# The input norm taken into the first head's projections, its fetches split by block

### What is the reference?

```python
h  = rmsnorm(x, g_mix_norm)          # x * rsqrt(mean(x^2) + eps) * g
z  = h @ w_in                        # all heads' q, k, v, retention q, k, v, gates
qa, ka = rmsnorm per 64 columns;  qr, kr = rotary(...)
o_a = softmax(q1 k1) v - lam * softmax(q2 k2) v     # chunk-causal, cache for the streams
o_r = retention(qr, kr, vr)          # decayed running state
x  = x + (sig(g_a) * o_a + sig(g_r) * o_r) @ w_o
x  = x + SwiGLU(rmsnorm(x));  x = x + sig(rmsnorm(x) @ w_ple_gate) * (p @ w_ple)
```

### What was edited?

The norm stage is gone. Its work becomes a set of items of head 0. H(n) (`turn_normed`) is the transposing of one block: H(2u+2) (oth) and H(2u+3) (own) stand in step u between the projections, for step u+1; H(0) and H(1) stand ahead of everything and H(32) (own block 16) in step 15. Its followers are SQ (`block_scale_x`: Square, Ln, Exp on ACT, 6 us ahead of H's end), HB (`normalise_x`: scaling on DVE, 3 us ahead) and HE (eviction straight into the slot of hT, by ACT for oth, `evict_normed`, and by DVE for own, `evict_own`). Head 0's projections wait for these evictions and fetch nothing; SP stores each slot to hT_scr for the other heads. The lambdas and the wait for the constants become an item K0 (`constants` on DVE, with the same work as before), 5 us into the planned order. H has weight 0 in the merge.

x blocks (ring of 5), hb (ring of 4) and the small vectors lie in parts of mixT that belong to later heads, the gain in KcT. H uses one bank of scores and one of sums, so that up to H(30) the scores have two banks and up to H(32) the sums have one. POOL asks for head 0's weights at the kernel's start. Head 1's weights are loaded at steps 8 to 14 of head 0, the first cache pieces at steps 15 and 16, after all 33 normalisations. Fetches are one DMA per block, two steps ahead, and k_own of the step before stands ahead of them.

```diff
     part("O", 0, 1)
+    if u < SAMP - 1:
+        items.append((("H", 2 * u + 2), 1024))
...
     part("X", 0, 1, 2, 3)
+    if u < SAMP:
+        items.append((("H", 2 * u + 3 if u < SAMP - 1 else 2 * SAMP), 1024))
...
+    fill = [(("H", n), 1024, 0) for n in range(2)]
...
+          "H": (("HE", 0.3), ("HB", -3.0), ("SQ", -6.0))}
...
+    order.append((5.0 * US, ("K0",)))
...
+def banks_of_scores():
...
+        b = SCORE_BANKS[n % 2] if place["S", *tile] < place["H", 2 * SAMP - 2] else SCORE_BANKS[n % 3]
...
+def banks_of_sums():
...
+        b = SUM_BANKS[0] if place[first] < place["H", 2 * SAMP] else SUM_BANKS[n % 2]
...
+TURN_BANKS = (SCORE_BANKS[2], SUM_BANKS[1])
+NX, NB = 5, 4
...
-def norm_phase(st, nc, sem, sb, psum, ident, epsT, x_own, x_oth, g_mix, c_ident, hT_scr, **_):
...
         def sync_engine(e):
-            def fetch_hT(u):
+            def fetch_hT(u, j):
+                t = u % NOWN
+                if NOWN <= u < NSTEP and (j == 0 or t < SAMP):
...
+                    q.wait_ge(scr_out[j][t % HT_SLOTS], 16 * (t // HT_SLOTS + 1))
+                    v = u - HT_SLOTS if j == 0 or (u - HT_SLOTS) % NOWN < SAMP else u - HT_SLOTS - 1
+                    q.wait_ge(proj_filled, fill_no("O" if j else "Y", *divmod(v, NOWN)) + 1)
+                    e.dma_start(out=hT[:, u % HT_SLOTS, j, :, :], in_=hT_scr[2 * t + j].rearrange("p (k c) -> p k c", k=8)).then_inc(
+                        ht_in[j][u % HT_SLOTS], 16)
+            def load_x(n):
+                if n <= 2 * SAMP:
+                    t, j = h_step(n)
+                    q.wait_ge(hb_done, n - NX + 1)
+                    e.dma_start(out=xt[:, n % NX, :], in_=(x_oth if j else x_own)[t * 128:(t + 1) * 128, :]).then_inc(xt_in[n % NX], 16)
+            def store_hT(t, j):
+                if j == 0 and t <= SAMP or t < SAMP:
+                    q.wait_ge((h_own, h_oth)[j], t + 1)
+                    e.dma_start(out=hT_scr[2 * t + j], in_=hT[:, t % HT_SLOTS, j, :, :].rearrange("p k c -> p (k c)")).then_inc(
+                        scr_out[j][t % HT_SLOTS], 16)
+            load_x(0)
+            e.dma_start(out=ident_f, in_=c_ident).then_inc(id_in, 16)
+            e.dma_start(out=gvec, in_=bc_rows(g_mix.tensor, 0, D)).then_inc(gm_in, 16)
+            for n in range(1, NX):
+                load_x(n)
...
+            load_x(NX)
+            load_x(NX + 1)
+            store_hT(0, 1)
+            store_hT(0, 0)
             for u in range(NSTEP):
+                if u < NOWN:
+                    load_x(2 * u + NX + 2)
+                    store_hT(u + 1, 1)
+                    load_x(2 * u + NX + 3)
+                    store_hT(u + 1, 0)
-                if 1 <= u < NSTEP - HT_SLOTS + 1:
-                    fetch_hT(u + HT_SLOTS - 1)
+                if u:
+                    write_keys(u - 1)
+                fetch_hT(u + HT_SLOTS, 1)
...
-                q.wait_ge(kf_done, u + 1)
-                e.dma_start(out=k_own[tok, h * 128:(h + 1) * 128], in_=kf[:, u % 2, :]).then_inc(k_out[u % 2], 16)
+                fetch_hT(u + HT_SLOTS, 0)
                 q.wait_ge(proj_drained, fill_no("Y", h, t) + 1)
...
             def project(kind, h, t, p):
-                    q.wait_ge(ht_in[u % HT_SLOTS], 16 * (u // HT_SLOTS + 1))
+                    if h == 0:
+                        q.wait_ge(h_oth if kind == "O" else h_own, u + 1)
+                    else:
+                        q.wait_ge(ht_in[kind == "O"][u % HT_SLOTS], 16 * FETCHED[kind == "O", u])
+            def turn_normed(n):
+                t, j = h_step(n)
+                q.wait_ge(hb_done, n + 1)
+                q.wait_ge((h_own, h_oth)[j], t)
+                for kt in range(8):
+                    mm = e.transpose(out=h_bank(n)[:, kt * 128:(kt + 1) * 128], in_=hb[:, n % NB, kt * 128:(kt + 1) * 128],
+                                     identity=ident[:, :])
+                mm.then_inc(h_filled, 1)
...
             def scores(kind, h, i, g):
-                q.wait_ge(exp_done, n - len(SCORE_BANKS) + 1)
+                if previous is not None:
+                    q.wait_ge(exp_done, previous + 1)
+                elif b == TURN_BANKS[0]:
+                    q.wait_ge(h_oth, SAMP)
...
+            def block_scale_x(n):
...
+                q.wait_ge(xt_in[n % NX], 16 * (n // NX + 1))
+                q.wait_ge(h_filled, n - NB + 1)
+                q.wait_ge(hb_done, n - NX + 1)
+                e.activation(out=hb[:, n % NB, :], in_=xt[:, n % NX, :], func=AF.Square, accum_out=ssq[:, k]).then_inc(sx_done, 1)
...
+            def evict_normed(n):
...
+                q.wait_ge(h_filled, n + 1)
+                q.wait_ge(scr_out[j][t % HT_SLOTS], 16 * (t // HT_SLOTS))
+                e.activation(out=hT[:, t % HT_SLOTS, j, :, :], in_=h_bank(n).rearrange("p (k c) -> p k c", k=8), func=AF.Copy).then_inc(
+                    (h_own, h_oth)[j], 1)
...
+            def normalise_x(n):
...
+                e.scalar_tensor_tensor(out=hb[:, n % NB, :], in0=xt[:, k, :], scalar=rsq[:, k:k + 1], in1=gvec, op0=ALU.mult,
+                                       op1=ALU.mult).then_inc(hb_done, 1)
+            def evict_own(n):
...
+                e.tensor_copy(out=hT[:, t % HT_SLOTS, 0, :, :], in_=h_bank(n).rearrange("p (k c) -> p k c", k=8)).then_inc(h_own, 1)
+            def constants():
+                q.wait_ge(consts_in, 16 * 15)
...
         def gpsimd_engine(e):
-                    if 2 <= t < 10 and t % 2 == 0 and h < NH - 1:
-                        load_weights(h + 1, t - 2)
+                    t0 = 2 if h else 8
+                    if t0 <= t < t0 + 8 and t % 2 == 0 and h < NH - 1:
+                        load_weights(h + 1, t - t0)
-                    if h == 0 and t in (11, 13):
-                        load_cache((t - 11) // 2)
+                    if h == 0 and t >= SAMP - 1:
+                        q.wait_ge(hb_done, 2 * SAMP + 1)
+                        load_cache(t - SAMP + 1)
```

More of the change, by code:

```diff
@@ L239, in fill_no, with fetch_counts @@
     return 50 * h + 3 * t + "OXY".index(kind)
+def fetch_counts(first):
+    return {(other, u): sum(1 for v in range(u % HT_SLOTS, u + 1, HT_SLOTS) if v >= first and not (other and v % NOWN == SAMP))
+            for other in (False, True) for u in range(NSTEP)}
+FETCHED = fetch_counts(NOWN)
+def banks_of_scores():
+    place, last = {item: n for n, item in enumerate(TENSOR)}, {}
+    out = []
+    for n, tile in enumerate(sorted(TILE, key=TILE.get)):
+        b = SCORE_BANKS[n % 2] if place["S", *tile] < place["H", 2 * SAMP - 2] else SCORE_BANKS[n % 3]
+        out.append((b, last.get(b)))
+        last[b] = n
+    return out
+def banks_of_sums():
+    place, last, out = {item: n for n, item in enumerate(TENSOR)}, {}, {}
+    for end, n in sorted(BLOCK_END.items(), key=lambda x: x[1]):
+        first = ("V", "P", *end[1:], 0) if len(end) == 3 else ("V", "C", end[1], end[3], 0)
+        b = SUM_BANKS[0] if place[first] < place["H", 2 * SAMP] else SUM_BANKS[n % 2]
+        out[end] = (b, last.get(b, 0))
+        last[b] = n
+    return out
+SCORES, SUMS = banks_of_scores(), banks_of_sums()
+TURN_BANKS = (SCORE_BANKS[2], SUM_BANKS[1])
+NX, NB = 5, 4
+OWN_BY_SCALAR = 0
 GA_RING, R_RING, Q_RING = 12, 11, 11
@@ L556, in sums_bank, with h_bank, h_step @@
     def sums_bank(end):
-        return SUM_BANKS[(BLOCK_END[end] - 1) % len(SUM_BANKS)]
+        return SUMS[end][0]
+    def h_bank(n):
+        return bank(TURN_BANKS[0 if n % 2 == 0 and n < 2 * SAMP else 1]).bitcast(BF16)
+    def h_step(n):
+        return (n // 2, 0 if n == 2 * SAMP or n % 2 else 1)
     last_tile = {}
@@ L715, in weigh @@
                 if g == 0:
-                    q.wait_ge(oa_drained, BLOCK_END[end] - len(SUM_BANKS))
+                    q.wait_ge(oa_drained, SUMS[end][1])
+                    if ob == TURN_BANKS[1]:
+                        q.wait_ge(h_own, NOWN)
                     q.wait_ge(vr_done, 17 * h + (i if kind == "P" else SAMP) + 1)
@@ L745, in tensor_engine @@
                     project(*item)
+                elif kind == "H":
+                    turn_normed(*item[1:])
                 elif kind == "T":
@@ L1039, in vector_engine @@
                 kind = item[0]
-                if kind == "D1":
+                if kind == "HB":
+                    normalise_x(*item[1:])
+                elif kind == "HE" and h_step(item[1])[1] == 0 and item[1] >= OWN_BY_SCALAR:
+                    evict_own(*item[1:])
+                elif kind == "K0":
+                    constants()
+                elif kind == "D1":
                     norms(*item[1:])
```

198 lines of the change are left out of this document (69 added, 129 removed).

### What does the profiler show before the change?

How to read it: one execution, slowest core, us unless ns; L and a number is a source line. 1 busy time by engine, 2 the same in 40 slices (tenths; PEclk the granted TensorE clock), 3 DMA queues, 4 the chain that set the end, 5 groups by cost and what they waited for, 6 DMA issues and landing times. The chain is left out here.

```text
span 2336.6 us, 59307 instructions; the slowest of 8 cores (2311.5 to 2336.6 us)
## 1 busy us (share of the span) xinstructions
PE 2061.1 (88%) x16682; PEld 1294.2 (55%) x16682; DVE 1458.0 (62%) x3998; ACT 1335.6 (57%) x3120; POOL 900.0 (39%) x1790
## 2 busy tenths in 40 slices
PE   3247999889999999899999999898789999999998
PEld 2123666567666666666666666666444555555444
DVE  4426877676876877877776787684354444444464
ACT  6524877677777677777777777678452111111164
POOL 1225555555555555555555555452100000000036
PEclk9998999999999999999999999999899999999999
DMA  8643447436526436535544544543861322322013
GB/s 279 217 107 96 88 86 117 84 71 123 98 74 127 95 77 126 99 78 116 105 83 99 103 92 92 101 92 46 129 162 29 46 37 32 44 39 32 1 45 127
DMA packets 203694, 215.63 MB, mean 92 GB/s; under 512 B 78896, under 2 KB 139696, under 8 KB 203248
## 3 DMA queue, kind: packets, MB, share of 16 engines
q0 software_dynamic: 114000, 82.26, 25.6%
q1 hardware_dynamic: 89376, 129.57, 18.1%
HBM read 248.68 MB, written 36.70 MB: 122 GB/s over the span
## 5 line engine op out<-in xcount | busy, mean ns | idle before, releaser
L624 PE MATMUL psum<-W,hT 128*128 128x512 bf16 (+1 forms) x3200 | 917.7, 377 | 107.1 <-DMA hT<-hT_scr 66.3
L792 ACT ACTIVATE PT<-psum 128x512 bf16<-128x512 f32 x1088 | 628.0, 603 | 108.0 <-PE psum L697 102.5
L723 PE MATMUL psum<-V,PT 128*128 128x129 bf16 x4352 | 429.4, 221 | 43.1 <-ACT PT L792 38.5
L723 PEld LDWEIGHTS psum<-V,PT 128*128 128x128 bf16 x4352 | 324.6, 99 | 225.5 <-issue 83.4
L697 PE MATMUL psum<-QTz,KT 128*128 128x256 bf16 x2176 | 419.2, 275 | 0.0
L624 PEld LDWEIGHTS psum<-W,hT 128*128 128x128 bf16 x3200 | 280.3, 99 | 176.5 <-issue 134.0
L1562 ACT ACTIVATE sgC<-psum 128x436 bf16<-128x436 f32 (+1 forms) x110 | 58.8, 534 | 396.8 <-PE psum L1473 396.8
L697 PEld LDWEIGHTS psum<-QTz,KT 128*128 128x128 bf16 x2176 | 192.2, 98 | 135.5 <-issue 2.6
L1623 DVE TENSOR_TENSOR x<-psum,x 128x1024 f32<-128x1024 f32 x136 | 166.4, 1224 | 90.2 <-PE psum L1487 89.0
L1487 PE MATMUL psum<-Wd,actT 128*128 128x512 bf16 x748 | 180.4, 379 | 4.6 <-DVE x L1623 4.6
L1473 PE MATMUL psum<-mixT,Wu 128*128 128x436 bf16 (+1 forms) x880 | 181.2, 349 | 3.4 <-DVE actT L1616 3.4
(11 more groups left out here) (162 smaller groups left out, 3702.1 us busy)
## 6 DMA issues: line engine op xcount, KB each, us to landing
hT<-hT_scr SPq DMA_DIRECT2D x128, 512.0 KB, 4.3
W<-w_in POOLq DMA_DIRECT2D x32, 512.0 KB, 6.9
KcT<-ckT POOLq DMA_DIRECT2D x64, 256.0 KB, 5.6
Vc<-cvp POOLq DMA_DIRECT2D x64, 256.0 KB, 7.0
xt<-x_own SPq DMA_DIRECT2D x17, 512.0 KB, 5.8
k_own<-kf SPq DMA_DIRECT2D x136, 64.0 KB, 1.7
v_own<-zy SPq DMA_DIRECT2D x136, 64.0 KB, 1.9
xtc<-x_own SPq DMA_DIRECT2D x17, 512.0 KB, 7.8
```

What stands on the lines that cost most here:

```text
L624: mm = e.matmul(bank(b, 0, w), lhsT=hT[:, u % HT_SLOTS, 1 if kind == "O" else 0, kt, :], rhs=W[:, h % 2, kt, c0:c0 + w], start=(kt == 0), ...
L723: mm = e.matmul(bank(ob, m * 129, (m + 1) * 129), lhsT=PT[:, n % 4, k * 256 + m * 128:k * 256 + (m + 1) * 128], rhs=V[:, h % 2, 2 * g + k, ...
L792: e.activation(out=PT[:, n % 4, 0:w], in_=bank(b, 0, w), func=AF.Exp, scale=0.125).then_inc(exp_done, 1)
```

### How fast was the old version?

| | |
|---|---|
| median of 3 runs | 2343.48 us (2343.33 to 2343.94) |
| profiled execution | 2338.14 us |
| its span, slowest core (core 3) | 2336.6 us |
| PE busy | 2061.1 us, 88% |
| DVE, ACT, POOL busy | 1458.0, 1335.6, 900.0 us (62, 57, 39%) |
| mean granted TensorE clock, core 3 | 0.982 |
| PE idle before projections, released by hT from HBM | 66.3 us in 36 places |
| PE idle before projections, released by weights | 34.5 us in one place |

### Faster or slower?

Run time went down by 4.7%.

The changed kernel takes 2230.76 us in the median (2226.17 to 2241.6) against 2343.4 before: a ratio of 0.9526 [0.949, 0.9561], or 112.6 us less, where 105 had been forecast. The profiled execution took 2233.03 us. Its slowest core is core 5, on which everything behind the last step, the output stage untouched by the change, ran at a granted clock of 0.94 and took 753 us; core 3, the profiled core of before, ran it at 0.99 in 739. Some executions of these kernels, the one before too, run the cores of one die or both at a lower granted clock and are some 3 to 11% longer; they are left out of the times given.

What follows compares the result with a forecast made beforehand. Norm stage, seam and hT waits held the kernel until step 8, TensorE (PE) bound it from there; -102 + 0 + 25 - 28 = -105 gave 2233 us profiled, 2238 on the median, range 2190 to 2288.

Steps and rivals of the forecast that it cites:

- The start: Kernel start to O(2): norm stage and seam go, constants near 42, O(2) 102 us sooner (92 to 109).
- The sum that gave 42: Constants' arrival: weights issued at 2 us, plus 32.7 from the seam, plus 7 for 2.1 MB more.
- Rival (c): Start: asking at once brings weights no sooner, as x and constants share the engines; 2248 us, chance 0.04.
- Steps 2 to 8: Head 0 without attention: hT waits go, two blocks a step come in; no change (-6 to +9 us).
- Steps 8 to 14: Head 0 beside attention: ACT short of room, PE waits 22 us more for PT; +25 (+7 to +49).
- The sums' bank: Head 0 beside attention: a block's first sum waits for the previous copy oa; 3 us, 0 to 13 possible.
- Later heads: After head 0: split fetches remove nearly all 43 us of hT waits, PT late next; -28 (-8 to -48).
- Rival (a): Later heads: split fetches give nothing, PT waits take the whole 43 us; 2266 us, chance 0.15.
- Rival (b): Head 0: VectorE becomes the bound, HB stretching from 1.28 to 1.85; 2256 us, chance 0.15.
- Rival (d): Head 0: each block's 5.6 us chain is paid in series, TensorE waiting at every H; 2364 us, chance 0.04.
- The total: Whole kernel: 105 us less, 2233 profiled, 2238 on the median; range 2190 to 2288, chance 0.62.
- The Trainium skill's rule weighed ahead: VectorE and GpSimd share SBUF, so HB would be longer; of kn's two rows one agreed, one did not.

Runs made afterwards that it cites:

- run 28: Not a follow-up run: the words belong to "PE had run 28 of the 48 projection matmuls", a count of matmuls.
- late weights: Changed kernel, but POOL asks for head 0's weights only after the first own block's eviction; 2235.78 us in one run.
- the run with all three reliefs: Changed kernel with two sums banks, HB and Square of blocks 18 to 32 over 128 columns; R(8) to R(16) 98.2 us (core 3), 103.9 (core 5).
- fetch-alone run: The kernel before with only the changed kernel's fetches, norm stage and seam as they were; 2291.4 us, ratio 0.9768.
- the relief: Changed kernel with H kept to one bank of scores, so sums keep two banks; 2226.9 us, ratio 0.9516.
- the whole late fetch: Changed kernel, from head 1 on one DMA for both blocks of the next step, asked for at the step's top; 2259.37 us, ratio 0.9658.
- the run with the short scaling: Changed kernel with HB over 128 of 1024 columns for blocks 18 to 32; R(8) to R(16) 108.8 us.

### Why the prediction held, and where it missed

**The start: -100 for -102.** The end is right; two of the points on the way are not. The constants came at 46 on core 5 (49 on core 3), not 42, and from there to the start of O(2) it took 10.5 us on both and not the 16.3 that the forecast took over from the seam: when the constants came, PE had run 28 of the 48 projection matmuls of steps 0 and 1, at the seam only 16 (core 3). The two errors nearly cancel, which is luck. VectorE did stop for the constants and PE did stop at H(4), as put down; but K0 is not alone there, since x of the next block stands behind the same 15 loads.

The sum that gave 42 counted from the weights' first issue, as if the constants were issued with it. At the seam they were, at 109.99 against 110.59. Here SP first issues five x blocks, the identity and the gain, and the first constant goes out at 6.93 on core 5, 4.2 us behind the weights. Issuing all 15 takes longer too: 29.6 us on core 5 and 34.0 on core 3, for 22.9 and 23.1 before, and the 7 us booked for the added bytes cover most of that. At the seam the issues had been short up to the tenth and long from there, in SP's rows of before (min/median/max ns, first and last start us):

```profile
L583 SPq DMA_DIRECT2D ov<-c_ov x1: 560/560/560, 113.8 to 113.8; - x1
...
L583 SPq DMA_DIRECT2D kf<-lam_q x1: 6741/6741/6741, 115.8 to 115.8; - x1
```

In after, core 5, the five from ov to lam_q take 3.6 to 4.7 us each and those behind them 0.4 to 1.6. The x blocks alone do not make that: with late weights and the same x blocks ahead, ov, smask and gsubs take 0.95, 0.72 and 1.20 us on core 5, and the long issues come later, up to 5.5 us each. That the traffic outstanding on both queues holds them is the likely reading; it was not tried by itself.

**Weights asked for at once.** The prediction let the constants, not the weights, set the start, and the run with late weights bears it out. Rival (c) falls: the first projection came 103 us sooner on core 3.

**Steps 2 to 8: -9 (core 5: -6) for 0.** This is the step that missed, on core 3 outside its own bounds. The sentence that fails is that two engines at nine tenths, in fixed orders, rarely run without waits. VectorE is busy 48.89 of 51.47 us, 95%: it is the bound and runs nearly through, and PE's longest sum of waits there is for it (knb above, 7.0 us). Its work was put at 9.0 us a step and is 8.1 (48.89 over six): the 5.75 it started from were read where kn's multiply took 803 ns, and it takes 540 here. The clock was left out too: with the stops for hT gone it is granted at 1.00 instead of 0.83, and PE's matmuls and 16 transposes a step together need 41.36 us, less than the 42.52 of before without them. That PE is not the bound shows on core 5 of the run with all three reliefs, which reach the last of these blocks alone. There the clock is 0.81, and the six steps take what they take at 1.00:

```profile
57.58:108.71 51.13, 48.02 (x300) 25.57 (x301) 47.95 (x115) 40.89 (x107) 43.01 (x68) 0.81 0.69 206
```

The fetch-alone run splits the term: on core 3 -18.7 from the waits for hT and what came with them, +9.6 with the norm's work in; on core 5 -11.5 and +5.6. The second part is not the norm's bare price, as VectorE's knb takes 1.50 us in the mean in that run on core 3 and 0.56 here.

**Steps 8 to 14: +30 for +25.** The size held; the reasons held in part. ScalarE is not over nine tenths busy but 83% (93.06 of 112.16), and PE's waits for PT come to some 12 us, not 22. Of these, 10.3 stand before the scores, which wait for the Exp two tiles back now that they have two banks. The prediction booked nothing for that, as the weighted sum behind them waits for the same Exp anyway; the weighted sum's own waits for PT are 1.4. The sums' bank was put at 3, and the relief is worth 3.5. VectorE, for which nothing was booked here, is worth as much.

Two small things in the sum: the forecast priced seven steps and the stretch has eight, and ACT's 8.43 us a step are its 50.56 over six, while 60 us are only 5.9 steps, so the room was 11 us and not 12.

No one engine is full (DVE is at 82%, PE at 83), and what a relief gives at one place is mostly paid at the next. The two steps in which attention starts, 20.3 and 17.3 us where 12.3 and 11.5 were, hold 13.8 of the 30; the prediction had spread the loss evenly. Which of the waits would be left if each fixed order were loosened is open.

**Later heads: -37 (core 5: -22) for -28.** As put: the waits for hT go entirely, and PT is late next. 43.0 us less 12.1 more for PT is 30.9. PE's idle time in the stretch falls from 98.6 to 69.0, its busy time by 7.3. On core 5, 28.4 us of waits for hT go and PT rises from 42.6 to 49.2. Both cores end at 1257.1, while they had begun at 1294.0 and 1278.8, and in the fetch-alone run at 1256.3 and 1256.4: what a core gains is how far its hT waits had kept it from a common floor, on which PT's 49 us are the largest wait left. Rival (a) asked for PT to take all 43; it took 12. The prediction gave the gain to the earlier place of the fetch in SP's order; the runs give about half of it or more to the halved DMA, which it had not priced. With neither, the whole late fetch, the stretch takes 1284.6 and 1285.8 us, near the 1294.0 and 1278.8 of before.

**Rival (b), HB stretched to 1.85 us.** HB's median is 1.28. VectorE became the bound of the early steps all the same, from count more than from length (HB's mean is 1.41 there). **Rival (d)** has nothing for it: PE waited for a block's scaling 1.4 us in steps 2 to 8.

**The total.** 2230.76 for 2238, well inside the range. On core 3 the terms that erred (-9, -9, +5, +2) partly cancel. The profiled executions differ by just the forecast 105 us, but that is luck, owed to core 5's output stage, 19 us longer than the same core's of before; core 3 alone gained 116.5.

### What carries over to other kernels?

Where a stage was folded into steps without attention, the fullest engine ran at 95% busy and set the time; price such a stage by that engine's busy time, and ask which clock will be granted once the old waits are gone. Where several orders are coupled and none is full, expect the loss to be spread, and a single relief to return only part of what its waits seem to promise: 3.5 of 6.9 us for the bank here. At a kernel's start count what is issued ahead of the small constants and how long the issues take, and not only the bytes: seven loads put the first constant 4.2 us behind the weights here, all 15 took 29.6 us to issue on core 5, and the next x block stood behind them.

### What did the runs show of the hardware?

Some of POOL's instructions grew slower beside a full VectorE. On POOL, steps 2 to 8, first before (core 3) and then after (core 5), swing, the gates' Eg, and the cast Sbf; behind them HB and kn on DVE in the same window of after:

```profile
L1089 POOL TENSOR_TENSOR rt<-z,sinT 128x192 f32<-128x192 f32 x6 | 3.5, 590 | 7.8 <-ACT Eg L777 7.8
L1125 POOL TENSOR_TENSOR Eg<-Eg 128x128 f32<-128x128 f32 x6 | 2.7, 447 | 0.0
L1157 POOL CAST Sbf<-S 64x128 bf16<-64x128 f32 x6 | 2.2, 359 | 18.6 <-DVE S L946 16.5 <-DVE S L942 2.1
```

```profile
L1153 POOL TENSOR_TENSOR rt<-z,sinT 128x192 f32<-128x192 f32 x7 | 7.0, 1003 | 1.6 <-ACT Eg L810 1.6
L1189 POOL TENSOR_TENSOR Eg<-Eg 128x128 f32<-128x128 f32 x6 | 5.1, 848 | 1.7 <-ACT Eg L851 1.7
L1221 POOL CAST Sbf<-S 64x128 bf16<-64x128 f32 x6 | 4.7, 780 | 0.4
...
L901 DVE SCALAR_TENSOR_TENSOR mixT<-mixT,KcT 128x1024 bf16<-128x1024 f32 x12 | 16.9, 1411 | 0.0
L945 DVE TENSOR_TENSOR kn<-z,rs 128x384 f32<-128x384 f32 x6 | 3.2, 539 | 0.0
```

These three take 1.7 to 2.2 times as long, and kn is back at 539 ns, not the 803 of the earlier trace rows; others on POOL keep their time (kf 727 ns for 718, R 490 for 500). Swing takes 1.37 us in the three steps of after in which more than half of it lies beside an HB, and 0.59 in the other three. From R(8) to R(16) the gates' product GA lies beside HB in most steps, and there the run with the short scaling takes HB's length away. GA on core 3, after and in that run:

```profile
L1196 POOL TENSOR_TENSOR GA<-Eg,gsubs 128x128 f32<-128x128 f32 x8 | 6.3, 788 | 11.0 <-ACT Eg L856 11.0
L1197 POOL TENSOR_TENSOR GA<-Eg,gsubs 128x128 f32<-128x128 f32 x8 | 3.9, 492 | 12.7 <-ACT Eg L856 12.7
```

So for GA a run shows that the long HB beside it is the cause; for swing it is read from the trace. The cast Sbf lies beside no HB and takes 680 ns in the fetch-alone run too, so its cause is another, and VectorE is not always spared: knb takes 1.50 us in that run. The Trainium skill's rule weighed ahead ("GPSIMD Engine Reference", section 1, Specifications: VectorE and GpSimd share SBUF interfaces, and instructions with two SBUF inputs contend) agrees with swing and GA; on HB it shows only as 1.41 us in the mean of these steps, for 1.28 in the median.

A 512 KB fetch that an engine waits for was better split in two. Asked for equally late, the halves land 3.8 us after issue and the whole 4.4, and halving, with a wait for each half, was worth 13.8 to 17.7 us. The Trainium skill, in "DMA: Bandwidth & Descriptors", section Bandwidth, advises batches of 1 MiB and more for a good share of the peak; here the DMA engines are about half idle (0.53 busy in the later heads), and what PE waits for is the first half's arrival, not the rate.
